# An encoder trunk in split precision: one subtraction moved, finer waits, five discarded products

**Trace summary.** How to read it: one execution, slowest core, us unless ns; L and a number is a source line. 1 busy time by engine, 2 the same in 40 slices (tenths; PEclk the granted TensorE clock), 3 DMA queues, 4 the chain that set the end, 5 groups by cost and what they waited for, 6 DMA issues and landing times.

```text
span 1989.9 us, 28528 instructions
## 1 busy us (share of the span) xinstructions
PE 1971.2 (99%) x10219; PEld 1670.0 (84%) x10219; DVE 1680.1 (84%) x1792; ACT 1311.9 (66%) x1486; POOL 27.6 (1%) x41
## 2 busy tenths in 40 slices
PE   9999999999999999999999999999999999999998
PEld 7888899788878888898888888888888888888886
DVE  7889767766677889667899999999999999999996
ACT  5645454544464554554788777877878788787885
POOL 0000000000010000000000000000000000000000
PEclk9999999999999999999899999999999999999999
DMA  9555436555546545346599999999999999999992
GB/s 316 170 170 185 149 128 207 177 190 189 188 143 201 180 156 194 132 144 212 184 378 365 364 349 357 378 366 355 354 354 378 366 354 358 359 377 356 358 337 77
DMA packets 313024, 524.96 MB, mean 264 GB/s; under 512 B 9924, under 2 KB 115140, under 8 KB 312900
## 3 DMA queue, kind: packets, MB, share of 16 engines
q1 hardware_dynamic: 310448, 518.00, 73.5%
q10 hardware_dynamic: 2452, 5.29, 1.1%
HBM read 520.64 MB, written 1.05 MB: 262 GB/s over the span
## 4 chain that ended last, share of the span: by engine, by line
PE 92%; DVE 4%; issue 2%; ACT 1%; POOL 0%; DMA 0%; SPq 0%; DVEq 0%; POOLq 0%; ACTq 0%
PE ps L1695 20%; PE ps L1697 19%; PE ps L1696 19%; PE ps L1709 18%; PE ps L1714 9%; DVE w_lo L923 2%; PE ps L2198 1%; PE ps L2117 1%; PE ps L1903 1%; PE ps L1927 1%; PE ps L2146 0%; PE ps L2147 0%; DMA raw<-in_w_in_dram 0%; PE ps L1861 0%; PE ps L1842 0%
## 5 line engine op out<-in xcount | busy, mean ns | idle before, releaser
L504 ACT ACTIVATE w_hi<-raw 128x1024 fp32r<-128x1024 f32 x982 | 1035.6, 1061 | 502.4 <-PE ps L1714 249.9
L923 DVE TENSOR_TENSOR w_lo<-raw,w_hi 128x1024 fp32r<-128x1024 f32 x982 | 1184.1, 1222 | 183.5 <-ACT w_hi L504 138.2
L1709 PE MATMUL ps<-hT,w_hi 128*128 128x512 f32 x1632 | 412.5, 395 | 4.0 <-DVE hT L959 3.1
L1695 PE MATMUL ps<-w_hi,moe 128*128 128x512 f32 x896 | 352.7, 394 | 0.0
L1697 PE MATMUL ps<-w_hi,moe 128*128 128x512 f32 x896 | 349.3, 390 | 0.0
L1696 PE MATMUL ps<-w_lo,moe 128*128 128x512 f32 x896 | 349.0, 389 | 0.0
L1709 PEld LDWEIGHTS ps<-hT,w_hi 128*128 128x128 f32 x1632 | 293.9, 189 | 60.4 <-issue 4.8
L1695 PE MATMUL ps<-w_hi,br_hi 128*128 128x512 f32 x616 | 241.7, 392 | 1.1
L1696 PE MATMUL ps<-w_lo,br_hi 128*128 128x512 f32 x616 | 239.9, 389 | 0.0
L1697 PE MATMUL ps<-w_hi,br_lo 128*128 128x512 f32 x616 | 239.9, 389 | 0.0
L1714 PEld LDWEIGHTS ps<-hT,w_lo 128*128 128x128 f32 x1632 | 222.6, 190 | 16.1
(11 more groups left out here) (256 smaller groups left out, 1555.1 us busy)
## 6 DMA issues: line engine op xcount, KB each, us to landing
raw<-in_moe_w_gate_dram SPq DMA_DIRECT2D x112, 1024.0 KB, 5.7
raw<-in_moe_w_up_dram SPq DMA_DIRECT2D x112, 1024.0 KB, 6.0
raw<-in_moe_w_down_dram SPq DMA_DIRECT2D x112, 1024.0 KB, 5.7
raw<-in_w_in_dram SPq DMA_DIRECT2D x92, 1024.0 KB, 4.9
raw<-in_w_branch_dram SPq DMA_DIRECT2D x12, 1024.0 KB, 5.0
raw<-in_dense_w_gate_dram SPq DMA_DIRECT2D x11, 1024.0 KB, 5.2
raw<-in_dense_w_up_dram SPq DMA_DIRECT2D x11, 1024.0 KB, 5.2
raw<-in_dense_w_down_dram SPq DMA_DIRECT2D x11, 1024.0 KB, 4.8
```

What stands on the lines that cost most here:

```text
L504: act.activation(w_hi[:, k % NSPL, cols], raw[:, k % RING, cols], ACT.Copy).then_inc(hi_ready, 1)
L923: dve.tensor_tensor(w_lo[:, k % NSPL, cols], raw[:, k % RING, cols], w_hi[:, k % NSPL, cols].bitcast(F32), ALU.subtract).then_inc(lo_ready, 1)
L1695: pe.matmul(o, l_hi, r_hi_, start=start, stop=False, skip_group_check=True)
L1709: pe.matmul(o, wh[:, kk, cols], hT[:, kk, :, :].rearrange("p a t -> p (a t)"), start=(kk == 0), stop=False, skip_group_check=True)
```

**Old kernel.**

| what | value |
|---|---|
| median of 3 runs | 1991.58 us |
| profiled execution, its time / its span | 1991.7 / 1989.9 us |
| granted TensorE clock, mean | 0.996 |
| PE busy | 1971.2 us, 99% |
| DVE busy | 1680.1 us, 84% |
| ACT busy | 1311.9 us, 66% |
| chain that ended last | PE 92%, DVE 4%, issue 2%, ACT 1% |
| router, turns of x on PE (L2067), start | 948.48, 951.15, 952.67 us |
| router, last scores on PE (L2077) | 953.14 us, for 2.97 us |
| router, rank sums on PE (L2097 to L2101) | 958.98 to 961.11 us |
| seven discarded products after them (L1781) | 960.97 us, for 3.09 us |
| selectors on DVE (L1487) | 962.47 us, for 0.87 us |
| gather on PE (L2117) | 964.25 us, for 4.07 us |

**Task.**

```
for i in range(DEPTH):                      # 2
    h = rms_norm(x, g_mix_pre[i])
    proj = h @ w_in[i]                      # first wide products of the mixer
    ... attention, recurrence, convolution, gates ...
    x = x + rms_norm(merged @ w_out[i], g_mix_post[i])
    h = rms_norm(x, g_ffn_pre[i])
    if i == 0:
        y = (silu(h @ wg) * (h @ wu)) @ wd  # dense, D_FF = 2816
    else:                                   # top 2 of 8 experts, D_FF_EXPERT = 3584
        val, idx = top_k(h @ router, 2); w = softmax(val)
        y = sum over e of combine[e] * ((silu(h @ wg[e]) * (h @ wu[e])) @ wd[e])
    x = x + rms_norm(y, g_ffn_post[i])
    x = x + rms_norm((p[i] @ ple_w_proj[i]) * sigmoid(rms_norm(x) @ ple_w_gate[i]), ple_g_post[i])
```

**Change tried.** Three edits. The split of unit 39 of every expert is made part 0 first, then the last `hidden`, then part 1 (for the other units the order stays). In the first wide unit after a norm TensorE waits for each tile instead of for each pair. In the router three discarded matmuls are issued ahead of `score(0, 1)` and two behind `turn(1, 1)`.

```diff
                     for u in range(2, U_EXP):
+                        split(turns, k0 + u, [0])
                         if u == U_EXP - 3:
                             hidden(NEC - 1)
-                        split(turns, k0 + u)
+                        split(turns, k0 + u, [1])
...
                     for kk in tiles:
-                        if norm is not None and kk % 2 == 0:
-                            h_split(norm, kk + 2)
+                        if norm is not None:
+                            h_split(norm, kk + 1)
                         for f in range(2):
                             high(f, kk)
...
                 score(0, 0)
                 turn(1, 0)
+                keep_awake(6, 3)
                 score(0, 1)
                 turn(1, 1)
+                keep_awake(5, 2)
                 score(1, 0)
                 score(1, 1)
                 p_turn(1)
```

**Predicted.** TensorE, 99% busy, was taken to bound the kernel, so only its few real gaps could be won. Experts 2.6, first wide products 1.2 and router 0.2 sum to 4.0 us, giving 1987.6 us, range 1985.3 to 1990.3.

**Effect.** Run time stayed within half a per cent, down by 0.22%.

The kernel with the change takes 1987.39 us (median of 12 runs, 1986.96 to 1989.57) against 1992.2 us of the kernel before in the same comparison (12 runs, 1990.69 to 1993.28). The ratio is 0.9978 with a 95% interval of 0.9969 to 0.9986: faster, by about 4.4 us (the means differ by 4.5 and the medians by 4.8 us). The interval holds 0.998, so it is not certain that the gain is over 0.2%. The profiled execution took 1987.05 us, its span is 1985.3 us against 1989.9 us, and its mean granted clock 0.999 against 0.996.

What follows compares the result with a forecast made beforehand.

Steps and rivals of the forecast that it cites:

- mean of the cases: Router: discarded products keep the clock up, gather up to 1.5 us sooner, or only postpone its fall; mean gain 0.2 us.
- the experts' term: End of each expert: high half's subtraction ahead of the product starts VectorE's chain 0.33 us sooner; eight experts save 2.6 us.
- the router's: Router: five discarded products against the clock's fall to half at 953 to 954 us; a mean gain of 0.2 us.
- Finer wait: First wide products: three waits for one tile instead of a pair, each 0.41 us sooner, 1.2 us, nothing given back.
- the likelier case: Router: the clock's fall is more likely only postponed, since thin products and a wait follow; mean gain 0.2 us.
- the very case that the forecast feared: Postponed half clock lasts ten microseconds over gather and first expert products: about 8 us lost, 1995.8 us; slower by over 0.2%: 0.06.
- The delay by the discards: Router: five discarded products cost 1.1 us at full clock, about 0.4 us reaching VectorE's chain by the later transposes.

**Why the prediction was right, and where it was not.**

TensorE is 99% busy and bounds the kernel. The main cause of the 4.4 us is a shorter gap of TensorE at the end of each of the eight experts: VectorE makes one of its four subtractions ahead of a product for which it had to wait, and the eight gaps fell from 4.40 to 2.43 us in total, 1.97 us less. With that move alone the kernel took 1989.94 against 1991.89 us, 2.0 us less, and the whole change lies 2.15 us below the same kernel without the move. The second part is the wait behind a norm for each tile instead of each pair: alone it took 1990.76 against 1991.67 us, 0.9 us less in the median and 1.3 in the mean, and TensorE's waits fell by 1.0 us. The third part is the five discarded products in the router, which keep TensorE's clock at full for longer. They lowered the mean by about 0.7 to 0.9 us beside the finer wait (1988.25 to 1987.51 us with the experts' move, of two comparisons, and 1990.56 to 1989.66 us without it, of one) and by 0.3 us alone. The medians differ by 0.2 and 1.2 us beside the finer wait, and alone the median did not fall at all. So this part is likely but not settled.

| part | forecast, us | measured, us |
|---|---|---|
| experts' subtraction ahead of the product | 2.6 | 1.8 to 2.15 |
| wait tile by tile | 1.2 | 0.9 to 1.3 |
| five discarded products | 0.2 (mean of the cases) | 0.7 to 0.9 beside the finer wait, 0.3 alone (means) |
| sum | 4.0 | 4.4 |

- **The total and the time** were forecast rightly: 1987.6 us, measured 1987.39 us. It was partly luck: the experts' term was too large and the router's too small, and the forecast set out from 1991.58 us, the median of three runs, where 12 runs gave 1992.2 us.
- **Experts: the mechanism held, the size was too large.** The forecast was that the chain of a product, four subtractions and the low half on VectorE would start 0.33 us sooner and that all of it would reach TensorE. It did start about 0.33 us sooner, but TensorE's wait fell from 0.56 to 0.30 us only. The chain caught up with ScalarE: its last subtraction now waits for a high half that ends at 1077.85 us, and that one for TensorE to free its buffer. The mis-sized term is 8 x 0.33; it was 8 x 0.25. The forecast checked only the high half of the first subtraction. The row that would have told it, in the trace before, is ScalarE's copy for the last one, three copies further on:

```profile
1079.50 1.06 ACT L504 ACTIVATE w_hi<-raw 128x1024 fp32r<-128x1024 f32 x1 [0.30 <-PE ps L1697]
```

This copy ends at 1080.56 us. The four subtractions ran there from 1077.44 to the low half at 1081.98 us, 1.14 us each, so the last one began at about 1080.85; begun 0.33 us sooner, at 1080.52 us, it would have been ahead of its high half.

- **Finer wait: right in place, nearly right in size.** The forecast was that three waits behind a norm would each end one VectorE step of 0.41 us sooner, 1.2 us in all. They went from 3.1 to 2.1 us in total, the two long ones from 1.34 to 0.95 us and the first only from 0.45 to 0.23 us. Nothing was given back later.
- **Router: the likelier case was named wrongly, as far as three traces tell.** The forecast thought that the five discarded products would only postpone the fall of the clock. With them two of three traces kept 1.00 throughout the router (the whole change, and the finer wait with the products). The third, the products alone, postponed it to about 961.7 to 965.1 us, over the discarded products and the start of the gather, the very case that the forecast feared; its price was small, 14.63 instead of 14.25 us from the first turn of x to the gather and 0.2 us on the gather itself, not 8 us, because the half clock ended after 3.4 us and not after ten.
- **The delay by the discards was overstated.** The forecast put 0.4 us on VectorE's chain, because the discarded products hold up the later transposes of x on TensorE. The copy behind the last turn did come 0.44 us later after the router's start (5.30 against 4.86 us), but the next instruction had waited for ScalarE anyway and came at 5.90 against 5.84 us: 0.06 us reached the chain.
- **The page of before was an unlucky one for the router.** It shows 15.77 us from the first turn of x to the gather, and three other executions with the same unchanged router took 14.81, 14.81 and 14.77 us (the experts' move alone, the finer wait alone, the whole change without its discarded products), against 14.25 us at full clock. The 1.5 us between the two traces are therefore not what the discards are worth: over these four executions the unchanged router lies 0.8 us above full clock in the mean, an estimate near the 0.7 to 0.9 us by which the means of the runs differ.

The clock fell at very different points of the same router code: at 953.6, 959.5, 958.2 and 951.9 us in the four traces with the unchanged router, whose own start lies within 1.2 us. That fits what the Trainium skill says in "TensorE: Matmul & The Clock Gate", section "What's actually happening": the throttle's watch over TensorE's activity runs on its own and isn't started by the kernel, so that the same program can be caught at different points. No run here shows the watch itself.

The single parts, measured alone, add up to 1.9 + 1.3 + 0.3 = 3.5 us in the means and the whole to 4.4. With a spread of two to three microseconds in each set of runs this difference of 0.9 us is not settled. The record has one hint. With the five products in both kernels the finer wait lowered the mean by 1.9 us (1991.57 to 1989.66 us, of two comparisons), more than the 1.3 us alone. With the products but without the finer wait six of 11 runs lie near 1992.2 us, 1.5 us above the others, and the one of them that was traced has a fall of the clock over the first wide products of the second mixer; none of the five traces with the finer wait has it. So the finer wait may also make that fall rarer, which one trace does not show.

**What to carry to other kernels.**

Where the bound engine is 99% busy, list its few waits, follow the one engine that ends each of them last, and look at the instruction just before: here one reordered subtraction gave 2 us in eight places, until the next engine's row became the bound. Check every link of the shortened chain for that next bound, not only the first. Before paying for products that keep the clock up, look at several executions: a fall under another engine's chain cost nothing here (with two discarded products the router took 14.21 us to its gather with such a fall, against 14.25 us at full clock), while one over dense products cost 1.6 us.

**What the runs showed of the hardware.**

- TensorE counted as busy did not keep the clock here: in the trace before the profile shows it 100% busy from 952 to 954 us with scores of 8 columns and four transposes, and the granted clock fell from 1.00 to 0.50 at 953.6 us.
- In two other traces of the same router code the clock stayed at full over these scores and fell after an idle stretch: TensorE had waited 1.92 us for VectorE, and the clock fell 0.7 us after it resumed (957.47 and 958.2 us with the finer wait alone) or 0.8 us after (958.68 and 959.5 us with the experts' move alone).
- In the router the half clock lasted between 3.4 us (unchanged router beside the experts' move alone, 959.5 to 962.9) and 10.2 us (the same router in the kernel before, 953.6 to 963.9).
- A fall behind the second mixer's norm, where TensorE idles 1.33 us behind its turns of 128 columns, cost 1.6 us in one trace (the discarded products alone) and was absent in the seven others, of which two have the same wait for each pair. It may be one of the reasons why runs of one kernel lie 1.5 us apart; no run isolated it.
